# Gate cells of two token blocks written by accumulating indirect DMAs instead of one-hot matmuls

**Profile.** One profiled execution on the slowest core, in us unless ns is written; L12 is line 12 of the kernel. 1 busy time (PEld: TensorE's weight loads), 2 busy tenths in 40 slices (PEclk: granted clock), 3 DMA queues, 4 the chain that ended last, 5 costly groups with the idle time before them and its releaser, 6 DMA issues. The chain is left out here.

```text
span 3235.6 us, 40909 instructions
## 1 busy us (share of the span) xinstructions
PE 3205.5 (99%) x16666; PEld 2808.9 (87%) x16666; DVE 2229.6 (69%) x2637; ACT 1115.4 (34%) x1156; POOL 944.2 (29%) x425
## 2 busy tenths in 40 slices
PE   8999999999999999999999999999999999999999
PEld 6887777888878899999999899889889988888887
DVE  3016665112037898888875898888888888888887
ACT  4123333444242134655643232232223233222221
POOL 4433333233333321111101233233323321223222
PEclk9999999999999999999999999999999999999999
DMA  3222222122333246899867999889989998898988
GB/s 144 94 102 78 78 75 80 67 74 109 126 124 117 91 171 248 302 324 332 321 225 294 343 346 349 331 330 357 350 321 343 356 340 305 317 338 340 344 321 312
DMA packets 171380, 778.11 MB, mean 240 GB/s; under 512 B 14064, under 2 KB 80752, under 8 KB 86384
## 3 DMA queue, kind: packets, MB, share of 16 engines
q1 hardware_dynamic: 127488, 457.77, 38.7%
q0 software_dynamic: 43776, 318.79, 26.2%
HBM read 731.10 MB, written 44.34 MB: 240 GB/s over the span
## 5 line engine op out<-in xcount | busy, mean ns | idle before, releaser
L405 ACT ACTIVATE wh<-raw 128x2048 fp32r<-128x2048 f32 x343 | 656.3, 1913 | 1057.3 <-PE bank L452 867.7
L425 PE MATMUL bank<-xh,wh 128*128 128x336 f32 (+1 forms) x2928 | 1004.4, 343 | 0.0
L427 PE MATMUL bank<-xh,wl 128*128 128x336 f32 (+1 forms) x2928 | 990.4, 338 | 0.0
L426 PE MATMUL bank<-xl,wh 128*128 128x336 f32 (+1 forms) x2928 | 988.5, 338 | 0.0
L1142 DVE TENSOR_TENSOR wl<-raw,wh 128x2048 fp32r<-128x2048 f32 x252 | 576.6, 2288 | 205.9 <-ACT wh L405 205.4
L411 POOL TENSOR_TENSOR wl<-raw,wh 128x2048 fp32r<-128x2048 f32 x92 | 424.5, 4614 | 722.7 <-ACT wh L405 722.5
L426 PEld LDWEIGHTS bank<-xl,wh 128*128 128x128 f32 x2928 | 550.8, 188 | 35.3 <-issue 1.9
L425 PEld LDWEIGHTS bank<-xh,wh 128*128 128x128 f32 x2928 | 550.4, 188 | 35.1 <-issue 1.9
L427 PEld LDWEIGHTS bank<-xh,wl 128*128 128x128 f32 x2928 | 549.7, 188 | 35.0
L450 PE MATMUL bank<-wh,xh 128*128 128x512 f32 x1328 | 517.4, 390 | 0.3 <-DVE wl L1142 0.3
L452 PE MATMUL bank<-wh,xl 128*128 128x512 f32 x1328 | 517.0, 389 | 0.0
(11 more groups left out here) (209 smaller groups left out, 2740.6 us busy)
## 6 DMA issues: line engine op xcount, KB each, us to landing
raw<-in_u SPq DMA_DIRECT2D x128, 1024.0 KB
raw<-in_v SPq DMA_DIRECT2D x128, 1024.0 KB
raw<-in_w_in SPq DMA_DIRECT2D x56, 1024.0 KB
gate_scratch<-arena SPq DMA_DIRECT2D x12, 2048.0 KB
arena<-gate_scratch SPq DMA_DIRECT2D x32, 768.0 KB, 9.2
raw<-in_w_out SPq DMA_DIRECT2D x16, 1024.0 KB
raw<-in_w_pq SPq DMA_DIRECT2D x16, 1024.0 KB
act_scratch<-arena SPq DMA_DIRECT2D x68, 168.0 KB
```

What stands on the lines that cost most here:

```text
L405: nc.scalar.activation(wh[s][:], raw[s][:], ACT.Copy).then_inc(hi_done, 1)
L425: nc.tensor.matmul(dst, w_h[:, c], xh[:, c, 0:width], start=(c == 0), stop=False)
L426: nc.tensor.matmul(dst, w_h[:, c], xl[:, c, 0:width], start=False, stop=False)
L427: last = nc.tensor.matmul(dst, w_l[:, c], xh[:, c, 0:width], start=False, stop=(c == KC - 1))
```

**Timings so far.**

- time, median of 3: 3238.76 us (3235.32 to 3241.51)
- span of the profiled execution: 3235.6 us
- TensorE matmul busy: 3205.5 us, 99%
- VectorE busy: 2229.6 us, 69%
- ScalarE busy: 1115.4 us, 34%
- GpSimd busy: 944.2 us, 29%
- granted TensorE clock: full in every slice

**Task.**

```python
def peer_ffn(xn, w_pq, sub_keys, u, v):           # T=512, D=2048, 8 heads, top 16, 128x128 experts
    q = (xt @ w_pq).reshape(T, PEER_HEADS, 2, PEER_HALF)
    s = jnp.einsum('thcd,hcnd->thcn', q, sub_keys)
    s1, i1 = lax.top_k(s[:, :, 0], PEER_TOPK)
    s2, i2 = lax.top_k(s[:, :, 1], PEER_TOPK)
    cand = (s1[..., :, None] + s2[..., None, :]).reshape(T, PEER_HEADS, PEER_TOPK * PEER_TOPK)
    cidx = (i1[..., :, None] * N_KEYS + i2[..., None, :]).reshape(T, PEER_HEADS, PEER_TOPK * PEER_TOPK)
    top_s, pos = lax.top_k(cand, PEER_TOPK)
    idx = jnp.take_along_axis(cidx, pos, axis=-1)
    g = jax.nn.softmax(top_s, axis=-1)
    ...
    h = gelu(einsum('ted,td->te', u[idx], x))      # 128 chosen experts of each token
    out = einsum('te,ted->td', g * h, v[idx])
```

**Modification.** The three dense blocks are treated in two ways. In SyncE's stream the part of `gate_scratch` that belongs to blocks 0 and 1 is filled with zeros, 32 DMAs of 512 KB, while the weights of the mixer are loaded. VectorE computes for each of the 128 choices of a token of these blocks the address of its cell (`place`). GpSimd then adds the gates into the cells, one indirect DMA for each choice, 128 cells of four bytes in each, 256 DMAs in all. Sixteen choices belong to one head and name different cells; a new head waits until those before it have landed. 64 of these scatters are issued ahead of the first pair gather, and four after each of the 48 gathers. Block 2 alone keeps the one-hot matmuls: 32 gate batches instead of 96, in units 40 to 55. ScalarE's share in the one-hot rows goes. The pair dots move from units 8 to 51 to units 13 to 44.

```diff
-GATE_FROM = 16
+SB = DB - 1
+GATE_FROM = 40
 GATE_STEP = 2
-GATE_UNITS = DB * 32 // GATE_STEP
+GATE_UNITS = 32 // GATE_STEP
-LOOK_ORDER = (2, 0, 1, 3)
-LOOK_AT = {1: GATE_FROM, 3: GATE_FROM + 38}
+LOOK_ORDER = (0, 2, 1, 3)
+LOOK_AT = {2: 8, 1: 12, 3: GATE_FROM + GATE_UNITS + 1}
-DOT_UNITS = sorted([8, 9, 11, 12, 13, 14, 15] + list(range(20, 39)) + list(range(21, 38, 3)) +
-                   list(range(40, 52)) + list(range(42, 52, 3)))
+DOT_UNITS = sorted(list(range(13, 33)) + list(range(16, 32, 2)) + list(range(17, 24, 2)) +
+                   list(range(35, 45)) + list(range(36, 46, 2))[:5] + [43])
+FILL = SB * P // GT * GRP * GT
...
+            def zero_gates(g):
+                sp.dma_start(gate_groups[g][:, 0:FILL].rearrange("p (a n) -> p a n", n=512),
+                             zeros.unsqueeze(1).broadcast_to([P, FILL // 512, 512])).then_inc(gates_zeroed, 16)
...
+            def scatter_gate(t, j):
+                if j == 0:
+                    pool.wait_ge(placed, t + 1)
+                elif j % TOPK == 0:
+                    pool.wait_ge(scattered[t], 16 * j)
+                nc.gpsimd.indirect_dma_start(
+                    out=gate_cells, out_offset=bass.IndirectOffsetOnAxis(ap=where[t][:, j:j + 1], axis=0),
+                    in_=best[:, t].rearrange("p h k -> p (h k)")[:, j:j + 1], in_offset=None,
+                    compute_op=ALU.add).then_inc(scattered[t], 16)
+
+            first_heads = 4
+            pending = [(0, first_heads)]
+            for h in range(PH):
+                pending += [(1, h)] + [(0, first_heads + 1 + h)] * (first_heads + 1 + h < PH)
+            pending = [(t, h * TOPK + j) for t, h in pending for j in range(TOPK)]
+            pool.wait_ge(gates_zeroed, 16 * NGRP)
+            pool.wait_ge(gwt_done, 1)
+            for j in range(first_heads * TOPK):
+                scatter_gate(0, j)
             pool.wait_ge(acc_stored, 16)
             pool.wait_ge(pair_chosen, PQ)
             for j in range(PN + NB):
...
                 nc.gpsimd.indirect_dma_start(
                     out=pair_rows[j % 2], out_offset=None, in_=u_rows,
                     in_offset=bass.IndirectOffsetOnAxis(ap=mine, axis=0)
                 ).then_inc(pair_gathered[j % 2], 16)
+                for t, slot in pending[4 * j:4 * j + 4]:
+                    scatter_gate(t, slot)
+            for t in range(SB):
+                pool.wait_ge(scattered[t], 16 * SLOTS)
...
+            def place(t):
+                first = 4 * t
+                nc.vector.tensor_copy(expert_u, slots[t][:, 0, :]).then_inc(place_step, 1)
+                nc.vector.tensor_scalar(partial, slots[t][:, 1, :], float(NGC * GRP * GT), place_of[:, t:t + 1],
+                                        ALU.mult, ALU.add).then_inc(place_step, 1)
+                dve.wait_ge(place_step, first + 2 + 2)
+                nc.vector.tensor_scalar(expert_m, expert_u, GRP - 1, None, ALU.bitwise_and).then_inc(place_step, 1)
+                nc.vector.scalar_tensor_tensor(out=partial, in0=slots[t][:, 0, :], scalar=float(P * NGC * GT),
+                                               in1=partial, op0=ALU.mult, op1=ALU.add).then_inc(place_step, 1)
+                dve.wait_ge(place_step, first + 2 + 4)
+                nc.vector.scalar_tensor_tensor(out=where[t], in0=expert_m, scalar=float(GT - P * NGC * GT),
+                                               in1=partial, op0=ALU.mult, op1=ALU.add).then_inc(placed, 1)
...
-            pe.wait_ge(gate_out, DB * 32 + len(GATE_BANKS))
+            pe.wait_ge(gate_out, 32 + len(GATE_BANKS))
```

More of the change, by code:

```diff
@@ L61 @@
 NGC = TD // GT
-GATE_FROM = 16
+SB = DB - 1
+GATE_FROM = 40
 GATE_STEP = 2
-GATE_UNITS = DB * 32 // GATE_STEP
+GATE_UNITS = 32 // GATE_STEP
 GATE_PARTS = (2, 5)
-LOOK_ORDER = (2, 0, 1, 3)
-LOOK_AT = {1: GATE_FROM, 3: GATE_FROM + 38}
-TURN_AT = (13, GATE_FROM + 12, GATE_FROM + 28)
-PAIR_TURN = GATE_FROM + 40
+LOOK_ORDER = (0, 2, 1, 3)
+LOOK_AT = {2: 8, 1: 12, 3: GATE_FROM + GATE_UNITS + 1}
+TURN_AT = GATE_FROM - 2
+PAIR_TURN = GATE_FROM + 8
 GM = 6
@@ L72 @@
 PN = SLOTS // PQ
-ACT_ROWS = [_b for _b in range(0, (TD - PT - PB) // 4, 2 * GATE_STEP)]
-assert GATE_STEP == 2
 QB = P // PB
 NB = SLOTS // QB
-DOT_UNITS = sorted([8, 9, 11, 12, 13, 14, 15] + list(range(20, 39)) + list(range(21, 38, 3)) +
-                   list(range(40, 52)) + list(range(42, 52, 3)))
-assert len(DOT_UNITS) == PN + NB and DOT_UNITS[PN - 1] == 38 and DOT_UNITS[PN] == 40
-assert GATE_FROM == 16 and UT % 16 == 0 and FULL == UT // GT and PAIR_TURN < GATE_FROM + (SLOTS - PB - PT) // 4 + 32
+DOT_UNITS = sorted(list(range(13, 33)) + list(range(16, 32, 2)) + list(range(17, 24, 2)) +
+                   list(range(35, 45)) + list(range(36, 46, 2))[:5] + [43])
+assert len(DOT_UNITS) == PN + NB and DOT_UNITS[PN - 1] == 32 and DOT_UNITS[PN] == 35 and DOT_UNITS[-1] == 44
+assert UT % 16 == 0 and PAIR_TURN < GATE_FROM + (P - PB - PT) // (4 * GATE_STEP)
+FILL = SB * P // GT * GRP * GT
 EPS = 1e-6
@@ L104 @@
 assert N_PQ % 2 == 1 and (LO_DVE - N_PQ) % 2 == 0
-assert GATE_STEP * GATE_UNITS == DB * 32 and GATE_FROM + GATE_UNITS < N_PROUNITS - 2
+assert GATE_STEP * GATE_UNITS == 32 and GATE_FROM + GATE_UNITS < N_PROUNITS - 2
 M_PQ = N_OUT - M_SHIFT
@@ L183, in build @@
         g_wt = sb("g_wt", [P, SLOTS])
+        token_of = sb("token_of", [P, SB])
+        place_of = sb("place_of", [P, SB])
+        quarter = sb("quarter", [P, 2], U32)
         arena = sb("arena", [P, 12432])
@@ L240, in build @@
         slots = [slots[0], slots[1], slots[2], slots[0]]
-        slotT = [at(o, 384).rearrange("p (a b) -> p a b", a=3) for o in (6656, 8192)]
+        slotT = at(6656, 384).rearrange("p (a b) -> p a b", a=3)
+        places = [at(8192 + P * t, P) for t in range(SB)]
+        where = [p.bitcast(U32) for p in places]
+        expert_u = at(0, P).bitcast(U32)
+        expert_m = at(P, P).bitcast(U32)
+        partial = at(2 * P, P)
         gsum = at(4864, 2 * TB * PH)
@@ L249, in build @@
         look = gl[:, 0:1024]
-        minus_g = at(7040, P)
         gate_piece = at(0, NKEYS * GT)
@@ L273, in build @@
         gate_groups = gate_dram.rearrange("g p c n -> g p (c n)")
+        gate_cells = gate_dram.rearrange("g p c (n o) -> (g p c n) o", o=1)
         gate_chunks = gate_dram.rearrange("g p c n -> c p g n")
@@ L344, in build @@
         hot_done = sem("hot_done")
-        minus_done = sem("minus_done")
-        diff_step = sem("diff_step")
-        row_done = sem("row_done")
+        gates_zeroed = sem("gates_zeroed")
+        place_step = sem("place_step")
+        placed = sem("placed")
+        scattered = [sem(f"scattered{t}") for t in range(SB)]
         gate_done = sem("gate_done")
@@ L596, in _ @@
             sp.dma_start(bf[:], b_forget).then_inc(const_loaded, 16)
+            def zero_gates(g):
+                sp.dma_start(gate_groups[g][:, 0:FILL].rearrange("p (a n) -> p a n", n=512),
+                             zeros.unsqueeze(1).broadcast_to([P, FILL // 512, 512])).then_inc(gates_zeroed, 16)
+            sp.wait_ge(const_base, 1)
             for n in (1, 2):
@@ L602, in _ @@
                     load(sp, k, w_in[i * 2 + k - 1], i, 2)
+                zero_gates(i)
             def load_x(tb):
@@ L620, in _ @@
                     load(sp, N_OUT + k, w_out[i * 2 + k], i, 2)
+                zero_gates(i + (N_OUT - 3) // 2)
             load(sp, N_PQ, w_pq[0])
@@ L654, in _ @@
                     store_h(k - 1, M_PRO + k - 1, (k - 1) % 2)
-                if k == 9:
+                if k == 13:
                     sp.wait_ge(all_chosen, 1)
@@ L673, in _ @@
                     sp.dma_start(acc[:, 0:DB, :], acc_dram).then_inc(acc_back, 16)
-                for q in range(NGC):
+                for q in range(P // GT):
                     if k == GATE_FROM + 1 + (8 * q + 7) // GATE_STEP:
                         sp.wait_ge(gate_out, 8 * q + 8 + len(GATE_BANKS))
-                        sp.dma_start(gate_chunks[q], gate_piece.rearrange("p (g n) -> p g n", g=NGRP)
+                        sp.dma_start(gate_chunks[SB * P // GT + q], gate_piece.rearrange("p (g n) -> p g n", g=NGRP)
                                      ).then_inc(gate_stored, 16)
@@ L687, in load_gates @@
                 sp.dma_start(g_grp, gate_groups[group]).then_inc(grp_loaded, 16)
-            sp.wait_ge(gate_stored, 16 * NGC + 16)
+            sp.wait_ge(gate_stored, 16 * (P // GT) + 16)
+            for t in range(SB):
+                sp.wait_ge(scattered[t], 16 * SLOTS)
             sp.wait_ge(choice_done, 1)
@@ L767, in _ @@
                            allow_small_or_imprecise_dtypes=True)
+            nc.gpsimd.iota(token_of[:], [[P // GT * GRP * GT, SB]], base=0, channel_multiplier=1,
+                           allow_small_or_imprecise_dtypes=True)
+            nc.gpsimd.iota(quarter[:, 0:1], [[0, 1]], base=0, channel_multiplier=1)
             nc.gpsimd.affine_select(out=neg_tri, in_=neg_ones, compare_op=ALU.is_ge, fill=0.0,
@@ L818, in _ @@
```

(91 more changed lines are left out.)

**Forecast.** TensorE was taken to bound the stage multiplying by u, with VectorE now waiting for GpSimd's stream. After the 68 us saving is counted, the stage ends near 1805 instead of 1722, about 80 us later: 3320 us, range 3240 to 3420.

**After the run.** Slower: a run takes 9.2% more time than it did.

The kernel became slower: 3532.44 us (median of 4, 3530.9 to 3537.05) against 3237.04 us for the kernel before, timed beside it. The ratio is 1.092, 95% interval 1.0904 to 1.0935, so 295 us were added. The profiled execution has a span of 3529.2 us. The prediction, 3320 us in 3240 to 3420, had the direction and somewhat under a third of the size (83 of 295 us).

A forecast was written before the change was run, and what follows sets the result against it.

The forecast's parts named there:

- gathers come late behind scatters: Stage multiplying by u: each late gather holds back a later unit's weight split in VectorE's order; stage ends about 80 us later.
- a scatter costs GpSimd what a gather costs: GpSimd's stream: a scatter, also writing 128 descriptors, was taken to cost the same as a gather; 1.4 us each.
- the first gather goes out near 1305 us: GpSimd's stream: starts near 1205 us; 64 scatters at 1.4 us with four waits for landing end near 1305.
- a cycle of a gather and four scatters takes 6.8 us: GpSimd's stream: about 6.8 us for each gather with four scatters, where the dot plan wants a gather every 4.3 us.
- the last dot were forecast for 1632 us: GpSimd's stream: 48 cycles of about 6.8 us end near 1632 us; the last dot follows.
- 22 units and 20 batches are left after the last dot: End of the stage multiplying by u: 151 + 21 us remain, so it ends near 1805 instead of 1722.
- 64 gate batches give back 68 us: TensorE, stage multiplying by u: removing 64 of 96 gate batches takes two thirds of their matmul time, 68 us, off.
- The 101.5 us: TensorE, stage multiplying by u: matmul time of all 96 gate batches, taken to lie on the path.
- The unit of 6.9 us: TensorE, stage multiplying by u: a unit is 48 matmul records of about 0.144 us, so 6.9 us.
- nothing but the scatters is added: Added work is 256 indirect DMAs on GpSimd beside 48 gathers; fills go to attention stages with DMA time to spare.
- The strongest way to the other side: GpSimd: a four-byte scatter well under 0.7 us hides the stream, the 68 us stay, 3172 us; faster overall given 0.19.

**Why the prediction was wrong.**

The main cause of the slowdown is GpSimd's instruction stream. It carries 256 accumulating scatters beside 48 gathers, VectorE's dot products wait for the gathers, and the weight splits that TensorE needs stand behind those dots. VectorE waited 381.3 us for gathers (20.6 before) and TensorE 252.0 us for splits. With the scatters alone taken out, the kernel took 3238.2 us instead of 3532.4.

- **That the time goes up because gathers come late behind scatters, VectorE waits in order, and TensorE idles: right.** Without scatters 294 us went away. In the kernel before GpSimd waited 322.6 us for VectorE; in the change its gathers waited for nothing but issue, as the prediction said the wait would turn round.
- **That a scatter costs GpSimd what a gather costs, 1.4 us with its gap: the step that failed.** It takes 1.54 us at the least and 1.77 on average, with the gap 2.07; 256 x 0.67 us more is 171 us. Two things were missing. The adding: with plain overwriting scatters the shortest fell to 0.954 us and the kernel took 3395.9 us, 137 us less than the change. And VectorE beside it: in the change the 149 scatters that ran beside no VectorE instruction took 1.55 us on average and 1.58 at most, while the 106 beside one of 1 us or more took 2.07 on average and 4.1 at most. The second was already to be read in the kernel before, where gathers took either 0.94 to 1.15 or about 2.75 us; a mean over 48 gathers, 1.43 us plus the gap of 0.30, was at hand, and 1.4 us for both together was below even that. No row of the kernel before shows the price of the adding.
- **That the first gather goes out near 1305 us and a cycle of a gather and four scatters takes 6.8 us: too low for the same reason.** The first gather started at 1340.0 us and a cycle took 10.65. The gathers in it were dearer as well, 1.85 us on average where 1.43 was measured before. The last cycle and with it the last dot were forecast for 1632 us; the last gather started at 1840.7 and the last dot ended at 1848.7. These 217 us are the whole miss of the forecast (212 us), but for a few us at the end of the stage.
- **That 22 units and 20 batches are left after the last dot, 172 us: close.** From the end of the last dot to the first gate load of the later stage it was 178 us, in the change and without scatters alike. The forecast is 6 us short because a unit was put too short, which a batch put too dear makes up in part (next point).
- **That 64 gate batches give back 68 us: too much.** With two batches in a unit TensorE's period is 9.17 us (weight splits at 1674.55 and 1683.72 us before the change), without batches 7.36 us (splits at 1206.59 and 1213.95 us in the kernel after the change). So a batch is 0.905 us of the path and 64 are 58 us. The 101.5 us are durations that overlap those of the other matmuls: between 1200 and 1720 us, for 38 us of them, another matmul was busy too. The kernel without scatters and with the dots spread over units 13 to 52 instead of 13 to 44 was 53.5 us faster than before (ratio 0.9837, interval 0.9821 to 0.9854), which bears this out. The unit of 6.9 us instead of 7.36 came from a mean over two kinds of record, in a stretch with batches: by these periods one of the unit's 48 records is worth 0.153 us and one of a batch's eight 0.113.
- **That nothing but the scatters is added: incomplete.** The change also squeezes the 48 dots from 44 units into 32. With two gather buffers, in the kernel without scatters, a unit with two dots took 12.46 us, because a gather waits until a dot has freed one of the buffers; a unit without batches is 7.36. Without scatters this plan took all the saving: 3238.2 us, against 3178.8 us with the dots spread. In the full change this cost hides behind the scatters, where each dot has to wait out a cycle of 10.65 us anyway: with the dots spread there the last dot ended no earlier (1857.7 us against 1848.7), and the kernel took 3482.2 us, 50 less, because eight units fewer were left behind it.
- **The strongest way to the other side, that scatters under 0.7 us hide wholly and the kernel takes 3172 us: not so.** Even the shortest plain scatter took 0.954 us, and with no scatter at all the kernel took 3238.2 us, for the plan of the dots.

The Trainium skill's page "GPSIMD Engine Reference", section Specifications, says that GpSimd's interfaces to SBUF are shared with VectorE and contend with VectorE instructions that have two SBUF inputs. The traces agree: at 1214.86 us of the span a scatter beside VectorE's two-input subtraction of 2.29 us took 2.81 us, and scatters with VectorE idle took 1.56.

This share of the scatters' cost is the smaller one: 256 x (1.765 - 1.55) is 55 us, against 256 x 0.59, 151 us, for the adding.

The granted clock fell as well, to 0.64 on average from 1300 to 1400 us, a mix of the levels 1.2 and 2.4 GHz, while TensorE was busy for a third of the time. It does not set when the last dot is done, since the gathers waited neither for TensorE nor for VectorE, only for GpSimd's own instructions; and the 178 us behind the last dot are the same in the change and without scatters. In the kernels in which the stream does not bind, what a lower clock costs was not separated.

With all scatters behind the last gather the kernel took 3604.9 us: the later stage then waits for the scatters instead of the dots. Other orders were not run. As an estimate, with VectorE never in the way 256 scatters at 1.85 us and 48 gathers at 1.30 are 536 us, which from 1205.6 us end near 1742, while the later stage began at 1729.2 us before the change. So no order of this one stream is likely to win while its first scatter waits for this lookup.

**What to carry to other kernels.**

Before work is moved to an engine with much idle time, multiply the count by the period of one instruction at its place, gap and neighbours included: 256 scatters x 2.07 us is 530 us, and the stretch from 1200 to 1720 us has 520. Even the mean price that the kernel before showed for a gather, 1.73 us with its gap, makes 526 us for all 304 DMAs. When two kinds of DMA share one instruction stream, ask who waits for the one that comes behind. And when work is taken out of a stage, its tight plans shrink with it: a chain of two buffers that was just hidden in 44 units was not in 32. Take the price of a matmul batch from the period of a unit with it and without it, not from the sum of overlapping durations.

**What the runs showed of the hardware.**

- An indirect DMA of 128 four-byte cells costs GpSimd 0.954 us at the least when it overwrites and 1.541 us when it adds. A gather of 128 rows of 8 KB took 0.936 us at the least in the kernel before and 1.00 in the change, so with 128 places each, four bytes or 8 KB and scatter or gather made next to no difference here.
- Of the scatters, all 54 that took more than 1.7 us in the change ran beside a VectorE instruction of 1 us or more; none of the 149 beside an idle VectorE took over 1.58.
- The scatters' landing cost little: before a new head the stream waited 1.70 to 1.80 us for the 16 before it among the first 64, once 4.9 us later on, and 12.0 us in all.
- Where it waits for nothing, the gap between two of GpSimd's DMA instructions is 0.30 us in every run, but for single longer ones such as 1.86 us at 1332.55 us in the change.
